# ConvFFN pairs: sums of the next products moved between the two halves of the tap pieces

### What is the reference?

```python
h2 = rms_norm(x, n2_pre) * (1 + sc2) + sh2
up = depthwise_conv(h2 @ ffn_w_up, fdw_w, fdw_b)      # width 3, over the 1152 tokens
a, gl = jnp.split(up, 2, axis=-1)
x = x + g2 * rms_norm((jax.nn.silu(a) * gl) @ ffn_w_down, n2_post)
```

### What was edited?

On GpSimd the low part of S4's weight goes ahead of the product of the tile before. On VectorE the side taps of the g part are split in their two taps, and the sum C12 goes between them, C11 ahead of them; the a part's side taps follow in the same tile and not in the next one, also split, and the last weight sum of the next tile (`s_last(j + 1)`) goes between them. The number and size of the operations stay.

```diff
@@ -1969,8 +1969,8 @@
             for j in range(PLAIN, FKT):
                 op_lo(op_no(j, U_S1))
                 op_lo(op_no(j, U_A12))
+                op_lo(op_no(j, U_S4))
                 product(j - 1)
-                op_lo(op_no(j, U_S4))
                 if j + 1 < FKT:
                     for x in (U_A11, U_S2, U_S3, U_A22):
                         op_lo(op_no(j + 1, x))
@@ -2377,11 +2377,12 @@
             B_lo_part(NT - 1)
 
 
-            def side_taps(j, kind):
+            def side_taps(j, kind, which=(0, 1)):
 
                 n0 = tap_no(j, kind) - 4
                 dve.wait_ge(q.fc0, c0_no(j, kind))
-                for n, w in enumerate((0, 2)):
+                for n in which:
+                    w = 2 * n
                     for piece_, (lo, hi) in enumerate(((0, LAT), (LAT, T))):
                         if n:
                             dve.wait_ge(q.ftap, n0 + piece_ + 1)
@@ -2444,11 +2445,8 @@
             T_lo_part(2)
             T_lo_part(3)
             side_taps(1, 1)
+            s_last(PLAIN)
             for j in range(PLAIN, FKT):
-                if j > PLAIN:
-                    ev(j - 1, EV_C12)
-                    side_taps(j - 1, 0)
-                s_last(j)
                 ev(j, EV_U2)
                 ev(j, EV_U3)
                 ev(j, EV_C21)
@@ -2456,9 +2454,14 @@
                     s_first(j + 1)
                 ev(j, EV_C22)
                 ev(j, EV_A2)
+                ev(j, EV_C11)
                 if j + 1 < FKT:
-                    side_taps(j, 1)
-                ev(j, EV_C11)
+                    side_taps(j, 1, (0,))
+                    ev(j, EV_C12)
+                    side_taps(j, 1, (1,))
+                    side_taps(j, 0, (0,))
+                    s_last(j + 1)
+                    side_taps(j, 0, (1,))
             g_lo_part(0)
             ev(FKT - 1, EV_C12)
             g_lo_part(1)
```

### What did one profiled run look like?

The page is one execution under the profiler, slowest core; times in us unless marked ns, Lnnn a source line. Parts: engine busy times, 40 slices in busy tenths (PEclk is TensorE's granted clock), DMA queues, the critical chain, the costliest instruction groups (busy, mean ns, idle before and its releaser), DMA issues.

```text
span 2300.1 us, 31642 instructions
## 1 busy us (share of the span) xinstructions
PE 2203.3 (96%) x12566; PEld 2011.6 (87%) x12566; DVE 1533.7 (67%) x1757; ACT 773.7 (34%) x1303; POOL 928.4 (40%) x602
## 2 busy tenths in 40 slices
PE   5899999999999899999999999989999999999998
PEld 2789989988988899999889998889999999978887
DVE  2479388388389467676435445587778777766776
ACT  2311101201201256665537233343333333344342
POOL 0314314314313266665211121055555555565654
PEclk9899999999999999999999999999999999999999
DMA  8333333333332445545544444312222121275653
GB/s 274 110 115 116 93 119 116 109 108 111 95 104 93 144 144 169 161 149 151 186 134 129 130 149 161 110 29 86 59 65 79 58 86 58 70 289 204 204 181 125
DMA packets 246545, 291.77 MB, mean 127 GB/s; under 512 B 12193, under 2 KB 198913, under 8 KB 246401
## 3 DMA queue, kind: packets, MB, share of 16 engines
q1 hardware_dynamic: 175553, 219.23, 29.7%
q10 hardware_dynamic: 69440, 65.82, 8.8%
q0 software_dynamic: 1408, 4.72, 0.5%
HBM read 222.71 MB, written 67.01 MB: 126 GB/s over the span
## 4 chain that ended last, share of the span: by engine, by line
PE 71%; DVE 12%; ACT 5%; issue 5%; POOL 4%; DMA 2%; SPq 0%; ACTq 0%; DVEq 0%; POOLq 0%
PE ps L906 70%; DVE f_cv L2390 6%; POOL f_cv L1959 3%; ACT f_cv L1721 2%; DVE f_in L2423 2%; DVE E L2399 1%; POOL O_lo L1954 1%; ACT f_cv L1727 1%; DMA ada_p<-in_ada_w 1%; PE ps L1062 1%; DVE T_raw L2351 1%; DVE E L2402 1%; ACT f_in L1324 0%; DVE A_lo L2054 0%; DVE A_hi L2053 0%
## 5 line engine op out<-in xcount | busy, mean ns | idle before, releaser
L2071 DVE SCALAR_TENSOR_TENSOR conv_y<-u_in,VC,conv_y 128x1167 f32<-128x1167 f32 x240 | 406.6, 1694 | 7.4
L1834 POOL TENSOR_TENSOR Wa_lo<-W_raw,Wa_hi 128x1024 fp32r<-128x1024 f32 x58 | 146.5, 2531 | 496.2 <-ACT Wa_hi L1324 495.9
L906 PE MATMUL ps<-A_hi,Wa_hi 128*128 128x384 f32 x768 | 265.5, 346 | 4.9 <-ACT hf L1365 4.1
L906 PE MATMUL ps<-A_lo,Wa_hi 128*128 128x384 f32 x768 | 263.5, 343 | 0.0
L906 PE MATMUL ps<-A_hi,Wa_lo 128*128 128x384 f32 x768 | 263.2, 343 | 0.0
L2390 DVE SCALAR_TENSOR_TENSOR f_cv<-f_in,VF,f_cv 128x1023 f32<-128x1023 f32 (+1 forms) x176 | 220.7, 1314 | 50.8 <-ACT f_cv L1721 50.6
L1834 POOL TENSOR_TENSOR D_lo<-F_raw,D_hi 128x1024 fp32r<-128x1024 f32 x66 | 162.4, 2464 | 97.9 <-ACT D_hi L1324 97.9
L2427 DVE TENSOR_TENSOR g_lo<-g_raw,g_hi 128x384 fp32r<-128x384 f32 x66 | 138.5, 2108 | 82.0 <-ACT g_hi L1324 82.0
L1954 POOL TENSOR_TENSOR O_lo<-E,O_hi 128x512 fp32r<-128x512 f32 x80 | 129.0, 1613 | 153.8 <-ACT O_hi L1324 153.8
L906 PE MATMUL ps<-Wb_hi,A_hi 128*128 128x512 f32 x432 | 171.7, 398 | 0.0
L906 PE MATMUL ps<-Wb_lo,A_hi 128*128 128x512 f32 x432 | 171.1, 396 | 0.0
(11 more groups left out here) (286 smaller groups left out, 5521.6 us busy)
## 6 DMA issues: line engine op xcount, KB each, us to landing
F_raw<-in_ffn_w_down SPq DMA_DIRECT2D x66, 512.0 KB, 3.7
F_raw<-in_ffn_w_up SPq DMA_DIRECT2D x44, 512.0 KB, 5.5
qt<-qkvg_d SPq DMA_DIRECT2D x36, 512.0 KB, 3.8
W_raw<-in_w_in SPq DMA_DIRECT2D x32, 512.0 KB, 4.5
W_raw<-in_w_in SPq DMA_DIRECT2D x64, 256.0 KB, 3.2
ada_w<-in_ada_w ACTq DMA_DIRECT2D x32, 512.0 KB, 5.0
g_d<-f_cv SPq DMA_DIRECT2D x22, 576.0 KB, 3.0
g_raw<-g_d SPq DMA_DIRECT2D x66, 192.0 KB, 3.7
```

The source lines that it names most:

```text
L906: return pe.matmul(out, l, r, start=start, stop=stop)
L1834: return pool.tensor_tensor(dst, x, Fv(hi), ALU.subtract)
L2071: dve.scalar_tensor_tensor(out=y, in0=x, scalar=tap, in1=y, op0=ALU.mult, op1=ALU.add).then_inc(q.conv_step, 1)
```

### How fast was the old version?

| | us |
|---|---|
| median of 3 runs | 2301.18 (2299.71 to 2301.8) |
| the profiled execution, its time | 2302.16 |
| its span | 2300.1 |
| busy, whole span: TensorE / VectorE / ScalarE / GpSimd | 2203.3 / 1533.7 / 773.7 / 928.4 |
| busy from 1581.4 to 1939.4 us (15 tiles, 358.0 us): TensorE / VectorE / ScalarE / GpSimd | 339.61 / 278.30 / 122.09 / 191.97 |
| granted TensorE clock in that stretch | 1.00 |

### What did the forecast say?

No engine full; a chain round VectorE, ScalarE and GpSimd bounds the 23.86 us tile. Terms -1.4, -1.1, +0.6, +0.4, +0.1 sum to -1.4 us, capped by TensorE; 23 us saved over 19 tiles gives 2278 us, range 2271 to 2294.

### Faster or slower?

Faster: a run takes 1.2% less time than it did.

| | before | after |
|---|---|---|
| median of 4 runs | 2301.49 us (2299.71 to 2302.99) | 2273.73 us (2272.85 to 2275.27) |
| span of the profiled execution | 2300.1 us | 2272.3 us |
| TensorE busy, 1581.4 to 1939.4 us | 339.61 of 358.0 us | 358.00 of 358.0 us |

The ratio is 0.9877, 95% interval 0.9865 to 0.9889: 27.8 us less (1.2%), clear of the noise and inside the range of the prediction.

The account below looks back on a forecast made before the run.

Parts of the forecast that it names:

- What bounds the tile: Paired ConvFFN up-projection: no engine full, TensorE stalls 1.22 us a tile on the f_in[0] copy; its own work ends the gain.
- The hidden centre tap and the sums: Per tile: second centre tap hidden behind remaining first taps, -1.4 us; two sums no longer standing alone, -1.1 us.
- C11 ahead of the g taps: On VectorE, the sum C11 placed before the taps: +0.1 us a tile.
- The last weight sum between the a taps: On VectorE, the last weight sum moves in between the second taps: +0.6 us a tile, its unblocked part.
- The product behind the low part: On GpSimd, product after S4's low part blocks E1 for most of its 2.69 us; first sums end about 0.4 us later.
- E1: First weight sum on VectorE, not a run: 1.66 us before; forecast to be blocked for most of the product's 2.69 us.
- E3: Later weight sum on VectorE (E<-F_raw,F_raw), not a run: 0.68 us before; the prediction gives it no term by name.
- what is left at the cap: Tile about 22.4 us, TensorE ending the gain at 1.22 to 1.45 us; 23 to 27 us over 19 tiles, 23 taken.
- some stall may stay: Reason given for taking 23 us from the 23 to 27 us expected over 19 tiles.
- The strongest way to the other side: Product, low parts and sums alternate badly: s_first 2.7 us later, no overlap kept in taps, +0.6 us a tile, 2313 us.

### Why was the prediction right, and where its size was short?

The main cause of the outcome: C12, the sum on VectorE that completes the a part of a tile, was moved from behind the g part's two side taps to between them, and the sum C11 from behind them to ahead of them. The a part's centre tap on ScalarE then runs beside the second g tap, the sums fill time that was idle or blocked, and the round through VectorE, ScalarE and GpSimd falls from 23.86 us a tile below TensorE's own 22.40 us. These two moves alone gave 2270.2 us against 2301.15 us; with only C12 put back behind the taps the changed kernel took 2309.12 us. The whole change gave 2273.73 against 2301.49 us, so its other parts (the weight sum between the a part's taps, the order on GpSimd) bought nothing and together cost 3.5 us.

- **What bounds the tile: right.** The prediction took from the trace that no engine was full, that TensorE stalled once a tile on ScalarE's copy out of PSUM into f_in, which has to wait for the a part's taps, and that the gain would end where TensorE is full. After the change TensorE was busy 358.00 of 358.0 us, and tiles were 22.40 us apart.
- **The hidden centre tap and the sums: right in kind, under-sized by 0.4 us.** Expected were 1.4 and 1.1 us less, with 0.1 us more for C11 ahead of the g taps, 2.4 us in all. With the two sums alone moved, the round was 21.0 us where TensorE doesn't yet hold it, 2.8 us less than 23.86. The sum C12 moved back behind the taps lengthened the tile from 22.00 (the whole change's own round) to 24.13 us, so C12's place is worth 2.13 us, which leaves 0.7 us for C11's. The step that the prediction had wrong is C11: ahead of the taps it didn't cost 0.1 us; it filled the 0.76 us in which VectorE waited for the g part's centre tap, so nearly the whole 1.41 us of the two sums went.
- **The last weight sum between the a taps: right.** 0.6 us more was expected. The four taps of the a part with that sum among them took 5.73 us, and 5.07 us without it: 0.66 us.
- **The product behind the low part: right in kind.** The low part of S4's weight was put ahead of the product on GpSimd. Expected was that this gives nothing and costs 0.4 us a tile, because the product then holds E1, the first weight sum on VectorE. With this part alone the tile became 0.28 us longer (24.14 against 23.86) and the kernel took 2309.64 against 2301.15 us; with this part taken out of the changed kernel it took 2272.5 us. Here 2.67 us of visible idle time were worth nothing, while E1 (1.66 to 3.04 us) and the weight sum behind it, E3 (0.68 to 1.77 us), took up that time as busy time. The Trainium skill, "SBUF — State Buffer", section "Who interferes with whom", says that a VectorE instruction with two SBUF inputs contends with a GpSimd instruction that reads SBUF, that the pair of ports they share is an exclusive lock, and that the order of issue decides who blocks. The trace agrees: in the changed kernel E1 ended 0.55 us after the product both where it started 0.18 us after the product's start (E1 3.04 us) and where it started 0.90 us after it (E1 2.33 us).
- **The step that was too small: what is left at the cap.** The chain was forecast at about 22.4 us, level with TensorE, and the lower end, 23 us in all, was taken because "some stall may stay". The chain's own round is 22.00 us, 0.4 us below TensorE, so no stall stays in the steady tiles. Of the two sizes that the prediction gave a stall, it took the lower: 1.22 us is the matmuls' wait and 1.45 us that of the weight loads (21.8 us in 15 tiles), while tile to tile it is 23.86 - 22.40 = 1.46 us. 19 times 1.46 is 27.7 us, and 27.8 us were measured against 23 predicted. So close a match is in part chance: in the traces the 19 tiles gave 28.0 us, and 1.8 us won behind them stand against 2.0 us lost ahead of them.
- **The strongest way to the other side** was that first sums and low parts alternate so badly that nothing is kept. With the order on GpSimd alone changed the first sums ended 0.3 us later, not 2.7 us, so it didn't come.

Not settled by a run of its own: what C11's place alone or C12's place alone gives to the kernel before (the 0.7 us for C11 is a difference of two runs), and how the 2.13 us of C12's place divide into hidden centre tap and C12 beside a low part. The traces give 1.42 us for the wait that went, and about 0.7 us for the sum.

### What carries over to other kernels?

Where several engines hand one tile round, look for the operation whose result another engine waits for, and put it as early in the in-order program of its engine as its inputs allow; one sum of 0.7 us, moved by two instructions, made the difference between 2309.12 and 2273.73 us here. Before a wait is removed, see what the released instruction would run beside: if the two exclude each other, as E1 and the product did, the wait only moves into the instruction's own duration. And take the cap of such a gain from the distance between tiles with the bounding engine full, not from that engine's recorded waits.

### What did the runs show of the hardware?

VectorE and GpSimd took turns at whole instructions. In the kernel with only the order on GpSimd changed, GpSimd ran the product and a low part back to back, and VectorE's waiting E1 was let in between them: the product ended at 1654.67, E1 ran to 1655.22, and the low part that GpSimd had started at 1654.63 took 1.73 us in place of 1.28. The sums into f_in, which read one operand from PSUM, were not held: in the changed kernel three took 2.07 us with a low part beside them, which itself took 1.30 us.
